# Moving weight splits, convolution taps, the query-key scaling and a table product in the gated-delta heads

### What does this kernel compute?

```python
def gated_delta_rule(q, k, v, beta, g):      # chunks of 64, S=512, 8 heads of 128
    ...
    a_low = jnp.where(strict, jnp.einsum('bhncd,bhnsd->bhncs', k_beta, k) * decay, 0.0)
    sol = lax.linalg.triangular_solve(eye + a_low, rhs, left_side=True, lower=True,
                                      unit_diagonal=True)
    ...
    attn_intra = jnp.einsum('bhncd,bhnsd->bhncs', q, k) * decay
    ...                                        # then a scan over the chunks

def gdn_mixer(hn, w_in, conv_w, a_log, dt_bias, o_gain, w_out):
    proj = hn @ w_in
    qkv, z, b_raw, a_raw = jnp.split(proj, ...)
    qkv = jax.nn.silu(causal_depthwise_conv(qkv, conv_w))   # width 4
    q, k, v = jnp.split(qkv, [GDN_KDIM, 2 * GDN_KDIM], axis=-1)
    q = l2_norm(heads(q, GDN_DK))
    k = l2_norm(heads(k, GDN_DK))
    ...
    o = gated_delta_rule(q, k, v, beta, g).transpose(0, 2, 1, 3)
    o = rms_norm(o, o_gain) * jax.nn.silu(zf)
    return o.reshape(b_, s_, GDN_VDIM).astype(hn.dtype) @ w_out
```

### What was edited?

It moves operations within the lists of the engines; no arithmetic is added or taken out. The product of the bias table goes from bank 6 behind the query-key sums to bank 0 ahead of them, and TensorE's wait for ScalarE's copy of it goes from the decay rows of head 0 (slot 0 of `FIRST_HEAD`) to the point ahead of the first period. The high and low halves of weight unit 3 go from ahead of period 0 into it. In period 0 the four query taps go from ahead of the first level's subtractions to behind them. In every period but the last, `scale_qk` goes from behind the second low half and the value taps to ahead of both.

```diff
--- before.py
+++ after.py
@@ -555,6 +555,9 @@
 
                 g, dense, last = p - 1, p < HEADS - 1, p == HEADS - 1
                 evac_z(p)
+                if p == 0:
+                    hi_half(3, 0)
+                    hi_half(3, 1)
                 if last:
                     out_fill(0)
                 load_ln_exp()
@@ -608,11 +611,9 @@
 
             pick(0)
             evac_qk(0)
-            hi_half(3, 0)
             qk_rstds(0)
-            hi_half(3, 1)
             act.wait_ge(tab_done, 1)
-            act.activation(tab_sb, ps[0:16, 6, :], ACT.Copy).then_inc(tab_made, 1)
+            act.activation(tab_sb, ps[0:16, 0, :], ACT.Copy).then_inc(tab_made, 1)
             evac_v(0)
             for p in range(HEADS):
                 period(p)
@@ -1203,6 +1204,8 @@
                 dve.tensor_tensor(AT[:, :, :], AT[:, :, :], bank(4), ALU.mult).then_inc(at_made, 1)
                 dve.wait_ge(attn_qk_done, p + 1)
                 dve.tensor_tensor(attnT[:, r, :, :], DT[:, :, :], bank(5), ALU.mult).then_inc(attn_made, 1)
+                if p == 0:
+                    lo_half(3, 0)
                 if p:
                     state(g, 0, 2)
                 dve.wait_ge(kt_done, p + 1)
@@ -1224,7 +1227,7 @@
                 if p:
                     lo_half(2 * p + 3, 0)
                 else:
-                    conv_q(1, range(4))
+                    lo_half(3, 1)
                 inverse_y(p, 0)
                 if last:
                     out_low(3)
@@ -1232,8 +1235,8 @@
                     lo_half(2 * p + 3, 1)
                 if p:
                     state(g, 2, 2)
-                if dense and p:
-                    conv_q(p + 1, (0, 1))
+                if dense:
+                    conv_q(p + 1, (0, 1) if p else range(4))
                 inverse_y(p, 1)
                 if last:
                     out_low(4)
@@ -1251,15 +1254,13 @@
                     lo_half(2 * p + 4, 0)
                 inverse_y(p, 4)
                 if dense:
+                    scale_qk(p + 1)
                     lo_half(2 * p + 4, 1)
                     conv_v(p + 1)
-                    scale_qk(p + 1)
                 inverse_y(p, 5)
 
             conv_v(0)
-            lo_half(3, 0)
             scale_qk(0)
-            lo_half(3, 1)
             for p in range(HEADS):
                 period(p)
             out_low(6)
@@ -1880,6 +1881,8 @@
             for i in range(BLOCKS - 2, BLOCKS):
                 m = dense_block(1, i, 2)
             m.then_inc(units_used, 1)
+            pe.wait_ge(conv_step, 4)
+            pe.matmul(ps[:, 0, :], tab_src[:, 0:P], tab_src[:, P:], start=True, stop=True).then_inc(tab_done, 1)
 
             cs = lambda c: slice(c * P, (c + 1) * P)
 
@@ -1896,8 +1899,6 @@
                 q, k, vv = [qkvz[:, p % 2, i, :] for i in range(3)]
                 if slot == ROWS_AT:
                     pe.wait_ge(picked, p + 1)
-                    if p == 0:
-                        pe.wait_ge(tab_made, 1)
                     if p:
                         pe.wait_ge(t_made, 6 * p)
                         pe.wait_ge(ti_made, 7 * p)
@@ -2044,8 +2045,8 @@
 
             pe.wait_ge(ba_gb, 4)
             qk_sums(0)
-            pe.matmul(ps[:, 6, :], tab_src[:, 0:P], tab_src[:, P:], start=True, stop=True).then_inc(tab_done, 1)
             pe.wait_ge(ba_rows, 3)
+            pe.wait_ge(tab_made, 1)
             for p in range(HEADS):
                 period(p)
             late = OUT_LATE[3:]
```

### Where does the old version spend its time?

One profiled execution on the slowest core, in us unless ns is written; L12 is line 12 of the kernel. 1 busy time (PEld: TensorE's weight loads), 2 busy tenths in 40 slices (PEclk: granted clock), 3 DMA queues, 4 the chain that ended last, 5 costly groups with the idle time before them and its releaser, 6 DMA issues.

```text
span 2283.1 us, 28735 instructions
## 1 busy us (share of the span) xinstructions
PE 2229.9 (98%) x11172; PEld 1834.8 (80%) x11172; DVE 1128.8 (49%) x1437; ACT 918.9 (40%) x1235; POOL 323.3 (14%) x271
## 2 busy tenths in 40 slices
PE   7999999999999999998999999999999999999998
PEld 5888888788888888876788888888788777888886
DVE  6666566444443323454544432255665655556522
ACT  5444555232222234574323222245565554444311
POOL 0322222320000110000300001200000034222211
PEclk9999999999999999999999999999999999999999
DMA  3311111122222222210222222322111223222221
GB/s 137 112 56 38 38 56 37 38 92 98 104 92 92 94 91 93 74 37 19 107 96 92 92 104 99 114 109 73 60 61 56 70 66 115 96 92 92 106 97 55
DMA packets 30607, 185.61 MB, mean 81 GB/s; under 512 B 3104, under 2 KB 5536, under 8 KB 10160
## 3 DMA queue, kind: packets, MB, share of 16 engines
q1 hardware_dynamic: 28496, 176.66, 21.7%
q0 software_dynamic: 2016, 7.60, 1.0%
HBM read 180.02 MB, written 7.37 MB: 82 GB/s over the span
## 4 chain that ended last, share of the span: by engine, by line
PE 93%; ACT 2%; DVE 2%; issue 1%; DMA 1%; POOL 0%; SPq 0%; DVEq 0%; POOLq 0%; ACTq 0%
PE ps L1726 25%; PE ps L1728 25%; PE ps L1727 25%; PE ps L1954 2%; PE ps L1940 2%; PE ps L1951 2%; PE ps L2385 1%; PE ps L2328 1%; PE ps L2368 1%; PE ps L2203 1%; PE ps L2165 1%; PE ps L2395 1%; DVE wl L924 0%; PE ps L2326 0%; PE ps L1985 0%
## 5 line engine op out<-in xcount | busy, mean ns | idle before, releaser
L1726 PE MATMUL ps<-xh,wh 128*128 128x512 f32 x1888 | 764.7, 405 | 15.8 <-DVE wl L924 10.0
L1728 PE MATMUL ps<-xh,wl 128*128 128x512 f32 x1888 | 739.1, 391 | 0.0
L1727 PE MATMUL ps<-xl,wh 128*128 128x512 f32 x1888 | 737.8, 391 | 0.0
L349 ACT ACTIVATE wh<-raw 128x2048 fp32r<-128x2048 f32 x144 | 275.3, 1914 | 543.8 <-PE ps L1728 543.5
L924 DVE TENSOR_TENSOR wl<-raw,wh 128x2048 fp32r<-128x2048 f32 x144 | 336.4, 2336 | 309.4 <-ACT wh L349 309.4
L1726 PEld LDWEIGHTS ps<-xh,wh 128*128 128x128 f32 x1888 | 356.5, 189 | 96.8 <-issue 14.5
L1728 PEld LDWEIGHTS ps<-xh,wl 128*128 128x128 f32 x1888 | 355.8, 188 | 77.1
L1727 PEld LDWEIGHTS ps<-xl,wh 128*128 128x128 f32 x1888 | 356.6, 189 | 71.6 <-issue 4.8
L1726 PE MATMUL ps<-hid_h,wh 128*128 128x512 f32 x528 | 208.0, 394 | 0.0
L1728 PE MATMUL ps<-hid_h,wl 128*128 128x512 f32 x528 | 207.0, 392 | 0.0
L1727 PE MATMUL ps<-hid_l,wh 128*128 128x512 f32 x528 | 204.9, 388 | 0.0
(11 more groups left out here) (343 smaller groups left out, 2934.8 us busy)
## 6 DMA issues: line engine op xcount, KB each, us to landing
raw<-in_stream SPq DMA_DIRECT2D x159, 1024.0 KB, 4.8
hankd<-tabd SPq DMA_DIRECT2D x1, 3072.0 KB, 16.7
hank<-hankd POOLq DMA_DIRECT2D x4, 768.0 KB, 5.1
hT<-in_xT SPq DMA_DIRECT2D x4, 512.0 KB, 5.6
keepd<-hT POOLq DMA_DIRECT2D x1, 2048.0 KB, 11.2
hT<-keepd POOLq DMA_DIRECT2D x8, 256.0 KB, 5.4
out<-hT SPq DMA_DIRECT2D x8, 256.0 KB, 2.1
raw<-in_stream SPq DMA_DIRECT2D x2, 512.0 KB, 8.2
```

The costliest lines, as they stand in the source:

```text
L349: act.activation(wh[:, s, :], raw[:, s, :], ACT.Copy).then_inc(hi_made, 1)
L1726: pe.matmul(out, w_hi, a_hi, start=start, stop=False)
L1727: pe.matmul(out, w_hi, a_lo, start=False, stop=False)
L1728: return pe.matmul(out, w_lo, a_hi, start=False, stop=stop)
```

### What were the times without the change?

| | before |
|---|---|
| median of three runs | 2284.85 us (2282.53 to 2285.58) |
| the profiled execution's own time | 2284.85 us |
| its span in the trace | 2283.1 us |
| TensorE busy | 2229.9 us, 98% |
| VectorE busy | 1128.8 us, 49% |
| ScalarE busy | 918.9 us, 40% |
| GpSimd busy | 323.3 us, 14% |
| mean granted TensorE clock | 0.993 of full speed |

### Faster or slower?

Run time went up by 1.1%.

| | before | after |
|---|---|---|
| median | 2283.69 us (2282.03 to 2285.58, 4 runs) | 2310.64 us (2305.08 to 2313.45, 4 runs) |
| ratio | | 1.0114, 95% interval 1.0092 to 1.0138 |
| span in the trace | 2283.1 us | 2311.6 us |
| TensorE busy | 2229.9 us | 2239.9 us |
| TensorE idle (span less busy) | 53.2 us | 71.7 us |

The change costs 27 us, 1.1%. It is slower, as forecast, but the time lies 4.6 us above the range. The profiled execution after the change took 2313.44 us, which is near the top of its runs; the one before took 2284.85 us.

The account below looks back on a forecast made before the run. TensorE was taken to bound the stage. Head 0 costs 3.8 us, five head ends 9.3, the first and last 5.0: 18.1 us on 2284.85, so 2303 us; predicted 2302.5 us, range 2297 to 2306.

Parts of the forecast that it names:

- the seven ends of heads: End of each head with a successor: TensorE waits for the later value taps, 1.9 us in five heads, about 2.5 in two.
- the table product: Start of head 0: TensorE waits for ScalarE's copy before any projection block and starts near 55.4, 3.0 us lost.
- the query taps behind the first level's subtractions: Inside head 0: taps end near 74.0, while TensorE arrives at block 16 at 72.5; 1.4 us lost.
- the waits of head 0 that were to vanish: Later in head 0: TensorE waits of about 0.2 and 0.4 us were to vanish.
- the term for a lower clock: Whole kernel: the prediction names no such term; its sum of 18.1 us holds only lost waiting time.
- The strongest way to the other side: Later heads: exponential comes earlier, VectorE never waits, only head 0's vanished waits count: 2284.2 us; chances 0.02 faster, 0.03 same.

### Why the prediction named the right cause and missed the size

**The main cause.** The change is slower because it puts operations on VectorE's and ScalarE's lists in an order in which TensorE, the engine that sets the end, waits for them: 18.5 us more idle time in the trace. The rest of the 27 us is TensorE's clock, which fell to half behind some of these waits. The strongest single part is the scaling of queries and keys: VectorE now sits waiting for ScalarE's exponential before it turns to the second low half and the value taps, and the next projection block waits for those taps. With the scaling as the only move TensorE waited 15.2 us more at the ends of the seven heads, and the kernel took 2300.36 us against 2283.83; with the scaling alone put back the changed kernel took 2290.43 us.

**Right: the seven ends of heads.** The prediction held that the scaling, put ahead of the low half and the taps, starts only when ScalarE's exponential is done, and counted 1.9 us of TensorE's time for five heads and 2.5 us for the first and the last. The trace has 1.97 to 1.99, 2.67 and 2.56 us. (Five times 1.9 is 9.5, not the 9.3 of its sum; this rounding decides nothing.) The exponential ends, then the scaling, the half and the taps run without a gap.

**Right: the table product.** ScalarE's copy of it, for which TensorE now waits before the first period, was said to hold back the first projection block by 3.0 us; the trace has 2.97.

**Right: the query taps behind the first level's subtractions.** TensorE was said to wait 1.4 us for them at block 16; it waited 1.5 us.

**Wrong, small: the waits of head 0 that were to vanish.** The prediction let two waits of 0.2 and 0.4 us in head 0 vanish. The one ahead of the key-key products went, but the one of 0.4 us ahead of the first level of the inverse grew to 1.3 us. The low halves of unit 3 now lie on VectorE's list around the operands that this level needs, and the first of them, which stands ahead, took longer: the last operand (the row at 69.56) was ready at 70.24 us, and TensorE started at 70.33. These are rows of GpSimd's and VectorE's timelines: in the changed kernel, twice with GpSimd's product first and once with the half first, and in the kernel with the scaling as the only move, from 418.47:

```profile
64.32 3.51 POOL L1626 TENSOR_TENSOR AM<-AT,mats 128x512 f32<-128x512 f32 x2 [63.87 <-DVE AT L1204]
64.76 1.93 DVE L1154 TENSOR_TENSOR wl<-raw,wh 128x1024 fp32r<-128x1024 f32 x1
...
69.56 0.68 DVE L1222 TENSOR_TENSOR T<-mats,ps 128x512 f32<-128x512 f32 x1
69.78 1.27 POOL L1626 TENSOR_TENSOR AM<-AT,mats 128x512 f32<-128x512 f32 x1 [0.70 <-DVE TI L1220]
70.16 1.97 DVE L1154 TENSOR_TENSOR wl<-raw,wh 128x1024 fp32r<-128x1024 f32 x1
...
121.47 1.22 DVE L1154 TENSOR_TENSOR wl<-raw,wh 128x1024 fp32r<-128x1024 f32 x1
122.14 1.69 POOL L1626 TENSOR_TENSOR AM<-AT,mats 128x512 f32<-128x512 f32 x1 [1.66 <-PE ps L1941]
...
418.47 1.27 POOL L1625 TENSOR_TENSOR AM<-AT,mats 128x512 f32<-128x512 f32 x1 [0.70 <-PE ps L1940]
418.49 2.33 DVE L1153 TENSOR_TENSOR wl<-raw,wh 128x1024 fp32r<-128x1024 f32 x1
```

A half took 1.22 us with GpSimd idle (at 155.50). The Trainium skill ("GPSIMD Engine Reference", section Specifications) says that GpSimd shares its SBUF interfaces with VectorE and contends with VectorE instructions that have two SBUF inputs. The trace agrees: the half reads two tiles of SBUF and took 1.93 to 2.33 us where GpSimd's product had started first; where the half had started first it kept its 1.22 us, and GpSimd's product took 1.69 us instead of 1.27 to 1.30. Weights were also arriving during the first two slow halves (a DMA share of 0.93 at the first), but not during the one at 418.49 (0.01), so this traffic is not needed for the effect. The new waits come to 21.0 us, of which 0.4 stood there before, against the 18.1 predicted; other waits of the kernel shrank by about 2 us, which the prediction did not count. That the net, 18.5 us, came out so close to 18.1 is in part luck.

**Wrong, and the reason for the miss: a wait was priced at its length alone.** The prediction added up the lengths of the waits, 18.1 us, and let that shift reach the end, as if TensorE went on after each wait at the speed it had before. It did not: the term for a lower clock, put at nothing, measured 5 to 7 us. Of the 28.5 us between the spans of the two profiles, 10.0 are longer busy time for the same number of products. These are the products behind the wait at the end of head 1, from the TensorE timeline of the changed kernel:

```profile
160.12 0.40 PE L1728 MATMUL ps<-xl,wh 128*128 128x512 f32 x1
160.35 0.40 PE L1729 MATMUL ps<-xh,wl 128*128 128x512 f32 x1
...
163.81 0.63 PE L1728 MATMUL ps<-xl,wh 128*128 128x512 f32 x1
164.24 0.63 PE L1729 MATMUL ps<-xh,wl 128*128 128x512 f32 x1
...
168.40 0.39 PE L1728 MATMUL ps<-xl,wh 128*128 128x512 f32 x1
168.63 0.39 PE L1729 MATMUL ps<-xh,wl 128*128 128x512 f32 x1
```

They start at full speed (products 0.23 us apart), drop to half of it, 1.2 instead of 2.4 GHz (0.43 us apart), and recover near 168 us. Over the 9 us from 160 the granted clock was 0.62, which is 3.4 us lost (9 x 0.38); the falls behind the first and the last wait cost about 1.7 us each. The stretches below full speed between 30 and 440 us lose 10.2 us in this way; set against 1.7 us lost at 20 to 25 us, which of these two profiles only the one before has, they give 8.5 of the 10.0 us. The other 1.5 us I did not trace.

That the waits cause these falls, and not the moved work, was shown by extra products in the waits: same waits, same order, TensorE working instead of idle. The clock stayed at 1.00 from 30 to 420 us in both profiles of this kernel. It took 2303.67 us, and beside the changed kernel on one chip 2304.74 against 2310.15 us. Five to seven of the 27 us are therefore the clock, and about 20 are waits. The predicted 2302.5 us lies 1 to 2 us below the time of the kernel with its clock held up there. The changed kernel's own times go with its clock: its fastest execution, 2305.08 us, had a mean clock of 0.994, its slowest, 2313.45 us, one of 0.990.

The falls do not follow every wait. The changed kernel had one behind four of its nine longest new waits, in both of its profiles in the same places; with the scaling as the only move, seven waits of 2.0 to 2.7 us left the clock at 1.00 in one execution (2297.94 us), while another of the same kernel, of which there is no trace, took 2310.12 us at a mean clock of 0.989. The Trainium skill ("TensorE: Matmul & The Clock Gate", section What's actually happening) says that the throttled rate is the default and that activity releases it, and that the number of slow products at a kernel's start differs from run to run. The extra products agree with the first: TensorE working in the waits kept the clock at 1.00 there. The traces agree with the second: of the two profiles with the extra products, one has a granted clock of 0.66 at 20 to 25 us, early in the kernel, and the other 1.00. What decides behind which wait the clock falls, these runs do not settle.

**The strongest way to the other side** named in the prediction was that the exponential would come early enough for VectorE not to wait. It did not: VectorE stood idle for 3.42 us ahead of the scaling, in the first head as in the second.

### What carries over to other kernels?

In an in-order list, an operation that waits for another engine holds up everything behind it: before moving it forward, ask when its input arrives and what the bounding engine needs from the operations that now stand behind it. Price a new gap of 2 to 3 us on TensorE not only by its length: in this kernel a gap was followed, not always, by a stretch at half clock that cost 1.7 to 3.4 us more, and independent products put into the gap took that part away. When the span grows, split it first into idle and busy time of the bounding engine: the same number of instructions with more busy time means that they ran slower.

### What did the runs show of the hardware that was not expected?

In the changed kernel the clock fell after TensorE had gone back to work, not in the wait: after the 1.99 us wait that ended at 159.78 us the projection products stood 0.23 us apart until 160.6, and 0.43 us apart at 164. That is not so in every kernel. With the scaling put back the clock had gone down inside the 2.97 us wait (0.71 from 56 to 57 us), so that the products behind it were slow from the first:

```profile
57.34 0.76 PE L1727 MATMUL ps<-xh,wh 128*128 128x512 f32 x1 [2.97 <-issue]
57.90 0.63 PE L1728 MATMUL ps<-xl,wh 128*128 128x512 f32 x1
58.33 0.63 PE L1729 MATMUL ps<-xh,wl 128*128 128x512 f32 x1
```

In the changed kernel it fell behind waits of 1.99 to 2.97 us, and not behind four others of 1.97 to 1.99 us.

A low half of 128 by 1024 on VectorE took 1.93 to 2.33 us when GpSimd's product had started before it, and 1.22 us when the half had started clearly first; then GpSimd's product was the one that took longer. Where GpSimd started only 0.02 to 0.03 us ahead it went either way: the half took 2.33 us at 418.49 with the scaling as the only move, but 1.21 us at 402.47 in the kernel before, where GpSimd's product took 2.36 us.
